# Moving the next item's time transposes behind the third inverse block of a Hyena long convolution

## The edit

In the list that `order` returns, the transposes of the next item now stand behind the third inverse block, where they stood behind the second. Nothing else differs.

```diff
-            out += [("Z", p) for p in range(0 if wide(i) else 2, 4)] + [("I", 0), ("I", 1)] + ([("T", i + 1)] if more else [])
-            out += [("I", 2), ("I", 3)]
+            out += [("Z", p) for p in range(0 if wide(i) else 2, 4)] + [("I", 0), ("I", 1), ("I", 2)] + ([("T", i + 1)] if more else [])
+            out += [("I", 3)]
```

## What the kernel has to compute

```python
def _long_conv(z, h_fwd, h_bwd, skip):
    length = z.shape[1]
    c = z.shape[-1]
    kcirc = jnp.concatenate([h_fwd, jnp.zeros((1, c), jnp.float32), h_bwd[:0:-1]], axis=0)
    zf = z.astype(jnp.float32)
    spec = jnp.fft.rfft(zf, n=2 * length, axis=1) * jnp.fft.rfft(kcirc, axis=0)[None]
    y = jnp.fft.irfft(spec, n=2 * length, axis=1)[:, :length]
    return y + zf * skip.astype(jnp.float32)
...
    zz = hx1.astype(f32) * _long_conv(hv, filt[:, 0, 0], filt[:, 0, 1], skip[0])
    zz = hx2.astype(f32) * _long_conv(zz, filt[:, 1, 0], filt[:, 1, 1], skip[1])
```

## The kernel as it stood

| what | value |
|---|---|
| median of three runs | 2605.86 us (2601.14 to 2605.9) |
| profiled execution, its own time | 2607.87 us |
| its span | 2606.1 us |
| TensorE (matmul) busy | 2511.2 us, 96% of the span |
| VectorE busy | 1537.9 us, 59% |
| ScalarE busy | 943.0 us, 36% |
| GpSimd busy | 481.9 us, 18% |

### Its profile

The page is one execution under the profiler, slowest core; times in us unless marked ns, Lnnn a source line. Parts: engine busy times, 40 slices in busy tenths (PEclk is TensorE's granted clock), DMA queues, the critical chain, the costliest instruction groups (busy, mean ns, idle before and its releaser), DMA issues. The chain is left out here.

```text
span 2606.1 us, 36416 instructions
## 1 busy us (share of the span) xinstructions
PE 2511.2 (96%) x14232; PEld 1538.0 (59%) x14232; DVE 1537.9 (59%) x2567; ACT 943.0 (36%) x1901; POOL 481.9 (18%) x462
## 2 busy tenths in 40 slices
PE   6999999899999999999999999999989999999997
PEld 4443343356676767666888888656434444444586
DVE  5747666635555556564179999776773245433543
ACT  5322212235555555554543434222541123211231
POOL 0104545500000001010035353422100000000000
PEclk9999999999999999999999999999999999999999
DMA  5824445333353435352343443445431121110132
GB/s 185 318 96 159 174 146 208 139 134 132 123 170 120 158 142 183 127 181 112 128 193 132 154 153 138 170 162 190 160 111 57 33 81 33 33 33 33 57 98 81
DMA packets 145266, 341.28 MB, mean 131 GB/s; under 512 B 8137, under 2 KB 102581, under 8 KB 138056
## 3 DMA queue, kind: packets, MB, share of 16 engines
q1 hardware_dynamic: 126312, 238.94, 26.6%
q0 software_dynamic: 18640, 93.72, 9.3%
q10 hardware_dynamic: 144, 6.29, 0.7%
HBM read 215.10 MB, written 130.12 MB: 132 GB/s over the span
## 5 line engine op out<-in xcount | busy, mean ns | idle before, releaser
L1293 PE MATMUL ps<-mem 128*128 128x512 f16 (+1 forms) x9312 | 1741.6, 347 | 24.5 <-ACT mem L1676 9.5
L1293 PEld LDWEIGHTS ps<-mem 128*128 128x128 f16 x9312 | 924.9, 102 | 810.9 <-issue 76.9
L2179 DVE CUSTOM_DVE_ANT_0 mem<-ps,mem 128x256 f32<-128x256 f32 (+2 forms) x288 | 90.2, 354 | 272.3 <-PE ps L1426 271.4
L850 ACT ACTIVATE mem<-mem 128x2048 f16<-128x2048 f32 (+1 forms) x56 | 108.6, 1940 | 385.1 <-DVE mem L868 385.0
L838 POOL PARTITION_ALL_REDUCE mem<-mem x56 | 48.3, 864 | 757.8 <-DVE mem L831 737.0
L1777 ACT ACTIVATE mem<-ps 128x512 f32<-128x512 f32 (+1 forms) x144 | 72.3, 502 | 313.6 <-PE ps L1439 313.2
L875 DVE SCALAR_TENSOR_TENSOR mem<-mem 128x2048 f16<-128x2048 f32 (+1 forms) x56 | 130.9, 2337 | 79.5 <-ACT mem L850 79.5
L1545 PE MATMUL ps<-mem 128*128 128x256 f32 x768 | 171.5, 380 | 0.6 <-POOL mem L1206 0.2
L1480 PE MATMUL ps<-mem 128*128 128x256 f32 (+1 forms) x640 | 168.8, 422 | 0.0
L1545 PEld LDWEIGHTS ps<-mem 128*128 128x128 f32 x768 | 144.5, 190 | 24.2 <-issue 5.5
L2211 DVE TENSOR_TENSOR mem<-mem 128x1024 f16<-128x1024 f32 x96 | 117.3, 1222 | 53.0 <-ACT mem L1798 52.8
(11 more groups left out here) (191 smaller groups left out, 2544.3 us busy)
## 6 DMA issues: line engine op xcount, KB each, us to landing
s_ks<-mem SPq DMA_DIRECT2D x96, 512.0 KB, 2.7
mem<-s_ks SPq DMA_DIRECT2D x23, 2048.0 KB, 9.0
mem<-in_w_in SPq DMA_DIRECT2D x44, 1024.0 KB, 5.9
s_sums<-mem POOLq DMA_DIRECT2D x24, 1024.0 KB, 4.3
mem<-s_sums SPq DMA_DIRECT2D x48, 512.0 KB, 3.7
s_uc<-mem POOLq DMA_DIRECT2D x24, 768.5 KB, 6.0
mem<-s_uc SPq DMA_DIRECT2D x18, 1024.0 KB, 7.1
s_og<-mem POOLq DMA_DIRECT2D x72, 132.0 KB, 2.2
```

What stands on the lines that cost most here:

```text
L850: act.activation(w_place(b)[:, 0, 0:chunks(b)], raw_of(b), ACT.Copy, scale=wscale[b % 3]).then_inc(S["w_hi"], 1)
L1293: mm = pe.matmul(out, lhs(a, k), rhs(b, k), start=(k == 0 and x == 0), stop=(k == kc - 1 and x == 2))
L2179: op = dve.tensor_tensor_reduce(l[:, x, c0:c1], ps[:, 2 + N % 2, 2 * P * x + c0:2 * P * x + c1], bias[:, x], -1.0, -NEG, ALU.add, ALU.min, ...
```

## Expected

It took TensorE and VectorE, both nearly full, to bound the long items; a butterfly 3.0 us later in seven of them adds 7 x 3.0 = 21 us, for a forecast of 2626 us, range 2615 to 2632.

## On the chip

The kernel now needs 0.77% more time.

| | before | after |
|---|---|---|
| median of five runs | 2605.86 us (2600.32 to 2606.64) | 2623.91 us (2616.22 to 2626.3) |
| profiled execution, its own time | 2607.87 us | 2626.3 us |
| its span | 2606.1 us | 2624.5 us |
| TensorE (matmul) busy | 2511.2 us | 2515.0 us |
| VectorE busy | 1537.9 us | 1533.9 us |

The kernel is slower: the ratio is 1.0077, with a 95% interval of 1.0057 to 1.0097, 18 us in the medians. Every engine runs the same instructions as before; the added time is nearly all waiting. TensorE's busy time is 3.8 us more for the same number of matmuls, that of the other engines does not grow by more than 0.8 us.

What follows compares the result with a forecast made beforehand.

Steps and rivals of the forecast that it cites:

- The saved wait of TensorE: At a long item's end, block 2 fills TensorE's 1.20 us wait, but block 3 starts where it did: no gain.
- The butterfly comes 3.0 us later: At a long item's end, transposes end at 1521.4 instead of 1518.41, delaying VectorE's butterfly and all behind it by 3.0 us.
- Seven items pay, wide items don't: The delay recurs in seven long items that follow a long one; wide items, VectorE busy 21.61 of 35.00 us, absorb it.
- 7 x 3.0 = 21 us: Total added time forecast: 3.0 us for each of the seven long items that follow a long one.
- the 3.0 us for an item: Growth claimed for each such long item, from the later end of the transposes on TensorE, with VectorE full.
- 3.69 us for block 2: TensorE's time for inverse block 2 ahead of the transposes, taken as half of the 7.37 us of two blocks.
- 1.9 us for the transposes: TensorE's time for the transposes behind block 2 without a wait, some 1.9 us by two profile rows, ending at 1521.4.
- two full engines that hold each other: In a long item of 42.40 us, TensorE busy 41.14 and VectorE 40.82, each waiting for the other at its end.

## Looking back

### Why the prediction was right

The prediction was 2626 us, slower; the measured time is 2623.91 us, and the mechanism was the one forecast. In what follows, the inverse blocks are numbered 0 to 3 (the transposes moved from behind block 1 to behind block 2), the butterfly is VectorE's first step on the next item, which needs the transposes, and a long item is the time from one butterfly to the next. The steps, one by one:

**The saved wait of TensorE is worth nothing.** The prediction said that block 2 would fill the 1.20 us that the transposes waited for VectorE, and that block 3 would still start when GpSimd has the fourth spectrum. That is what the trace after shows: the transposes no longer wait, and the weight load of block 3 starts 0.12 us after GpSimd's fourth spectrum, in both kernels (1577.04 after 1576.92, and 1521.90 after 1521.78).

**The butterfly comes 3.0 us later, and VectorE can't make it up.** This is the main cause of the measured outcome. From VectorE's last read of the signal spectra to the butterfly it was 2.08 us and is 5.11 us, 3.03 us more, and VectorE's idle time ahead of the butterfly went from 0.55 to 3.59 us. VectorE was busy for 40.8 us of the 42.4 of a long item, so it had no time to make this up, and the item grew from 42.41 to 45.25 us. Runs isolate it. With the order of before and only a delay of 4.78 us put ahead of the butterfly, an item grew by 4.64 us and the kernel took 2638.62 us where the kernel before took 2601.47 us on that chip. With only the last quarter of the transposes moved, an item grew by 1.6 us and the kernel took 2613.13 us against the same 2601.47. With 3.2 us of VectorE's work an item left out of the changed kernel, it took 2602.53 us against 2601.47: the loss was gone, though everything on TensorE stood in the changed order.

**Seven items pay, wide items don't.** With the move made in the wide items alone the kernel took 2601.01 us against 2601.47 us, and each wide item 40.95 us as before. Seven long items make 7 x 2.84 = 19.9 us in the trace. The spans of the two profiled executions differ by 18.4 us and the medians by 18.05 us; the profiled execution of the kernel after had come to its first butterfly 1.6 us sooner than that of the kernel before (1313.22 and 1314.86), ahead of the first moved transposes.

**The size was a little high.** 7 x 3.0 = 21 us was forecast, and the stretch of seven long items grew by 19.9 us. The term that was off is the 3.0 us for an item, which measured 2.84. The delay ahead of the butterfly was right (3.03 us), in part by luck. It was added up from 3.69 us for block 2 and 1.9 us for the transposes. Block 2 held the transposes up by 3.53 us (1571.01 to 1574.54) and they took 2.05 us, and the two differences cancel; the two rows that the 1.9 us was said to come from add to 2.32 us. From the butterfly to VectorE's last read the loop then became about 0.19 us shorter, which the prediction did not have. Before, the first operation of the recombination (VectorE's putting together of the four inverse blocks) began 0.78 us after the operation ahead of it began, just behind ScalarE's copy of the first half of block 3 (done at 1524.59, the operation at 1524.72). After, that copy is done 3.0 us before (at 1579.73), and the operation follows at 0.60 us, like its neighbours.

**What the picture lacked.** The prediction held TensorE and VectorE to be two full engines that hold each other. With VectorE relieved by 3.2 us an item, in the order of before, the item shortened by only 0.23 us, and the kernel took 2601.37 us against 2600.49 us. What stood next was not TensorE's busy time but a loop through TensorE, ScalarE's copies of the filter spectra, VectorE's products and GpSimd, 42.18 us long; TensorE was busy for 41.2 us of it. This did not touch the forecast, since the change lengthens the other loop. It means that a shorter recombination on VectorE would not have made the change a gain either: with VectorE relieved so, both orders take 42.2 us an item.

### What to carry to other kernels

A wait on the busiest engine is worth only what the next wait behind it leaves: fill it, and look at once whether the following instruction starts any earlier. When work is put ahead of instructions that feed another engine, follow that engine round until the same instruction comes again; if it is busy for nearly the whole period, each microsecond of delay is paid in every period (4.64 us for 4.78 in the long items here), and if it has slack for it, it costs nothing (3.46 us later in a wide item, and 40.95 us as before). Before relying on a gain from relieving one loop, look how far the next loop lies behind it; here it was 0.23 us.

### What the runs showed of the hardware

In one kernel three idle additions were put on VectorE, ahead of the butterfly, as a delay. They had both inputs in SBUF and ran beside GpSimd's additions and subtractions. They took 4.74 us for three, where an operation of the same form and size on line 2286 took 1.23 us at its shortest and 1.42 us in the median in the kernel before; the two of 1024 elements had a mean of 2.11 us, and GpSimd's line 1206 took 2.24 us beside them in place of 1.27. The butterfly's first operation, which reads PSUM and SBUF, took 1.22 us in the kernel before, in the same place beside the same GpSimd operations (it began at 1519.68, GpSimd's line 1206 at 1520.51 with its usual 1.27 us). So these VectorE operations and GpSimd's held each other up where VectorE read two operands from SBUF, and not where one came from PSUM. The Trainium skill has a rule for the first of these: by "SBUF — State Buffer", section "SBUF: two separate sides", a VectorE operation with two SBUF inputs and a GpSimd operation that reads SBUF take a shared port pair in turns, and the later one stands still until the other is done. The trace of this run agrees, with 4.74 us in place of an estimated 2.95.
